# Normalised rows held in PSUM banks 2 and 3 while the next unit's mixing uses four banks

## The diff under test

Before the dots of every unit, ACT copies `normed` into two PSUM banks: banks 2 and 3 in units 1 and 2 and for the rest of unit 0 (from row 20 on), banks 0 and 1 in unit 3. All dots read that copy. Mixing of units 1 to 3, which used banks 0 to 5, is moved to banks 0, 1, 4 and 5. So products that had banks of their own now follow each other through the same bank, with waits between: the second half of the S5 input waits until the first has been read, S5's output waits for the copies of the low-rank products, the score pairs stand elsewhere, and the pair products are read in two parts. All four tables of ROWS_BY are new. The counts of gathered rows, dots, row sums and weight loads stay the same.

```diff
-        "late_t1a": 0, "late_t1b": 0, "late_t1c": 0, "late_id1": 2, "square": 2, "exp0": 13,
-        "gate0": 13, "scale": 14, "exp1": 14, "gate1": 14, "turn": 14, "turned": 17, "bc0": 17,
...
+        "late_t1a": 0, "late_t1b": 6, "late_t1c": 6, "late_id1": 8, "square": 8, "exp0": 10,
+        "gate0": 16, "scale": 16, "exp1": 16, "gate1": 17, "turn": 17, "turned": 17, "bc0": 17,
...
-            return (quad(6), quad(7)) if n == 0 else ((quad(3), quad(4)), (quad(2), quad(5)))[hf]
+            return (quad(6), quad(7)) if n == 0 else (quad(4), quad(5))
...
-            return ((2, 3), (4, 5)) if n else ((2, 5), (6, 7))
+            return ((4, 5), (1, 1)) if n else ((2, 5), (6, 7))
+
+        def mask_at(n, par):
+
+            return 2 * par if n else 0
...
+        def lora_out(n):
+
+            return (quad(4)[:, 0:2, :], quad(5)[:, 0:2, :], quad(4)[:, 2:4, :]) if n else tuple(quad(i)[:, 0:2, :] for i in (2, 5, 3))
...
+        def level_banks(n, k):
+
+            return ((k - 1) % 2, k % 2, (k - 1) % 2) if n else (0, 1, 2)
...
-        hb_psum = {0: bank_all[:, 6:8, :], UNITS - 1: bank_all[:, 0:2, :]}
-        HB_COPIES = {0: 2, UNITS - 1: 4}
+        HB_BANKS = ((6, LEAD), (2, ROWS)), ((2, ROWS),), ((2, ROWS),), ((0, ROWS),)
+        HB_COPY = {(0, 0): 0, (0, 1): 1, (1, 0): 2, (2, 0): 3, (3, 0): 4}
...
-        def dot_in_psum(n, q):
-
-            return n == UNITS - 1 or n == 0 and q < LEAD
+        def hb_copy(n, q):
+
+            return int(n == 0 and q >= LEAD)
+
+        def hb_view(n, i):
+
+            b0 = HB_BANKS[n][i][0]
+            return bank_all[:, b0:b0 + 2, :]
...
-            def normed_copied(n):
+            def normed_copied(n, c=0):
 
                 act.wait_ge(f_h, n + 1)
+                if n:
+                    row_used(act, ROWS * (n - 1) + max(DOTS_AT))
                 for i in range(2):
-                    A_(hb_psum[n][:, i, :], normed[:, n % 2, 512 * i:512 * i + 512], ACT.Copy).then_inc(hb_ok, 1)
+                    A_(hb_view(n, c)[:, i, :], normed[:, n % 2, 512 * i:512 * i + 512], ACT.Copy).then_inc(hb_ok, 1)
...
-                if n == UNITS - 1:
-                    normed_copied(n)
+                normed_copied(n, int(n == 0))
...
-                        if kind == 0 and dot_in_psum(n, q):
-                            if q == 0:
-                                dve.wait_ge(hb_ok, HB_COPIES[n])
-                            ins = stt(row2, row2, 1.0, hb_psum[n], ALU.mult, ALU.mult, accum_out=dots[:, slot:slot + 1])
-                        elif kind == 0:
-                            ins = stt(row, row, 1.0, hb, ALU.mult, ALU.mult, accum_out=dots[:, slot:slot + 1])
+                        if kind == 0:
+                            c = hb_copy(n, q)
+                            if q == c * LEAD:
+                                dve.wait_ge(hb_ok, 2 * HB_COPY[n, c] + 2)
...
+                            ins = stt(row2, row2, 1.0, hb_view(n, c), ALU.mult, ALU.mult, accum_out=dots[:, slot:slot + 1])
...
+            def cleared(b):
+
+                none, ident4 = cum[:, 0, 0:1].broadcast_to([P, P]), ident[:, :].unsqueeze(1).broadcast_to([P, 4, P])
+                mm(quad(b), none, ident4, start=True, stop=False)
...
-                def s5_to_model(half_):
-
-                    if half_:
-                        pe.wait_ge(x_mid, 3 * n - 1)
-                    else:
-                        pe.wait_ge(mix_s, n + 1)
-                        pe.wait_ge(tok_ok, n + 1)
+                def s5_to_model():
+
+                    pe.wait_ge(mix_s, n + 1)
+                    pe.wait_ge(tok_ok, n + 1)
                     w = chunk(n, "out2").rearrange("p (k c) -> p k c", c=D_MODEL)
-                    for k in range(2):
-                        last = mm(bank[5][:, :], glu_o[:, k, :], w[:, k, 512 * half_:512 * half_ + 512], start=k == 0, stop=k == 1)
-                    last.then_inc(chunk_done if half_ else x_half, 1)
+                    for half_ in range(2):
+                        for k in range(2):
+                            last = mm(bank[4 + half_][:, :], glu_o[:, k, :], w[:, k, 512 * half_:512 * half_ + 512], start=k == 0, stop=k == 1)
+                        last.then_inc(chunk_done if half_ else x_half, 1)
...
                 def s5_input(hf):
 
                     pe.wait_ge(u4_ok, n + 1)
+                    if n and hf:
+                        pe.wait_ge(z_ok, 2 * n + 1)
...
-                    if n == 0:
+                    if n:
+                        pe.wait_ge(lora_ok, n + 1)
+                    else:
...
+                        pe.wait_ge(x_mid, 3 * n)
                     elif n:
                         pe.wait_ge(exp_ok, 2 * n + 1)
+                        pe.wait_ge(aT_ok, 2 * n + 1)
...
+                    upper, lower = slice(0, 64), slice(64, P)
+                    products = [(nb[0], 0, "km", "al", upper), (nb[1], 0, "km", "al", lower), (nb[0], 2, "bm", "rp", upper), (nb[1], 2, "bm", "rp", lower)]
+                    products[2:2] = [(kb[0], mask_at(n, 0), "km", "rp", upper)]
+                    products.append((kb[1], mask_at(n, 1), "km", "rp", lower))
+                    for b, at, left, right, ps_ in products:
+                        if at == mask_at(n, 0) and b == kb[0]:
+                            pe.wait_ge(masked, n + 1)
+                        elif b == kb[1]:
+                            pe.wait_ge(mats_out, 2 * n)
+                        for pr in range(2):
+                            last = mm(quad(b)[:, at + pr, :], rw[left][ps_, pr, :], rw[right][ps_, pr, :], start=True, stop=True)
+                        if b == kb[0]:
+                            last.then_inc(mats_out, 1)
...
-                to_eight(n, "bc0", 2)
+                to_eight(n, "bc0", 4)
...
-                        s5_to_model(1)
+                        score_pair(0)
+                    if k == 4:
+                        score_pair(1)
```

More of the change, by code:

```diff
@@ L361, in score_banks @@
             kv, at = P * (n % TILES + 1), 256 * pairs[0] if n == 0 else 0
-            return bank[3 + m if n else (4, 3)[m]][:, at:at + 2 * kv * len(pairs)].rearrange("p (a k) -> p a k", k=kv)
+            return bank[4 + m if n else (4, 3)[m]][:, at:at + 2 * kv * len(pairs)].rearrange("p (a k) -> p a k", k=kv)
         def score_bank(n, g):
@@ L389, in v_bank, with kk_spread, s5_at, solve_bank @@
         def v_bank(n):
-            return 3 if n else 5
+            return 5
         def mask_banks(n):
-            return ((2, 3), (4, 5)) if n else ((2, 5), (6, 7))
+            return ((4, 5), (1, 1)) if n else ((2, 5), (6, 7))
[3 more added lines that the diff above has]
+            return (quad(4)[:, 0:2, :], quad(5)[:, 0:2, :], quad(4)[:, 2:4, :]) if n else tuple(quad(i)[:, 0:2, :] for i in (2, 5, 3))
+        def kk_spread(n):
+            return quad(4 if n else 2)[:, 0:2, :]
+        def s5_at(n):
+            return 2 * P if n else 0
+        def level_banks(n, k):
+            return ((k - 1) % 2, k % 2, (k - 1) % 2) if n else (0, 1, 2)
+        def solve_bank(n):
+            return 1 if n else 2
+        def state_bank(n):
+            return 0 if n else 2
+        def bonus_sums(n):
+            return quad(0)[:, 2:4, :] if n else quad(2)[:, 0:2, :]
+        def attend_bank(n):
+            return 4 if n else 3
+        def o_bank(n):
+            return 5 if n else 4
+        def turn_bank(n, i):
+            return i if n else 2 + i
         def tok_bank(n):
@@ L405, in key_bank @@
         def key_bank(n, i):
-            return ((0, 1, 4, 5) if n else (0, 4, 5, 0))[i]
+            return ((4, 5, 4, 5) if n else (0, 4, 5, 0))[i]
         def s5_bank(n):
@@ L790, in lora @@
                     for b in range(2):
-                        own.add(A_(rw["ep"][:, b, :], bank[2][:, P * b:P * b + P], ACT.Tanh, scale=0.5,
+                        own.add(A_(rw["ep"][:, b, :], lora_out(n)[0][:, b, :], ACT.Tanh, scale=0.5,
                                    bias=half[:, 2 * layer + b:2 * layer + b + 1]))
-                        own.add(A_(rw["a"][:, b, :], bank[5][:, P * b:P * b + P], ACT.Tanh, scale=0.5,
+                        own.add(A_(rw["a"][:, b, :], lora_out(n)[1][:, b, :], ACT.Tanh, scale=0.5,
                                    bias=half[:, 4 + 2 * layer + b:4 + 2 * layer + b + 1]))
                     act.wait_ge(s_act, own.count)
-                    A_(rw["g"][:, :, :], quad(3)[:, 0:2, :], ACT.Copy).then_inc(lora_ok, 1)
+                    A_(rw["g"][:, :, :], lora_out(n)[2], ACT.Copy).then_inc(lora_ok, 1)
                     act.wait_ge(lora_ok, n + 1)
@@ L838, in s5_root @@
                     act.wait_ge(gss_ps, n + 1)
-                    A_(norm_columns("s5"), bank[s5b][:, 0:1], ACT.Sqrt, bias=eps[:, 0:1], scale=1.0 / 256).then_inc(norm_sd, 1)
+                    A_(norm_columns("s5"), bank[s5b][:, s5_at(n):s5_at(n) + 1], ACT.Sqrt, bias=eps[:, 0:1], scale=1.0 / 256).then_inc(norm_sd, 1)
                     act.wait_ge(norm_sd, norm_count(n, "s5"))
```

(151 more changed lines are left out.)

65 lines of the change are left out of this document (26 added, 39 removed), and 82 rows, old and new, of the table ROWS_BY.

## The computation

```python
for l in range(DEPTH):
    h = rms_norm(x, norm_mix[l])
    cols = h @ w_in[l]
    y_a = diff_attention(...)      # 4 heads, chunk-causal
    y_b = s5_mixer(...)            # diagonal complex state space, GLU
    y_c = rwkv7_mixer(...)         # delta-rule state, decay
    x = x + concat([y_a, y_b, y_c]) @ w_out[l]
    x = x + peer_ffn(rms_norm(x, norm_ffn[l]), ...)

# peer_ffn, for a block hb of 128 tokens
expert = ...                       # 8 heads x top 16 of 16384, per token
u_sel = jnp.take(u_tab, expert, axis=0)
act = gelu(einsum('thkd,td->thk', u_sel, hb))
v_sel = jnp.take(v_tab, expert, axis=0)
out = einsum('thk,thkd->td', gate * act, v_sel)
```

## Baseline

| what | value |
|---|---|
| median of three runs | 1765.9 us (1763.79 to 1768.39) |
| the profiled execution: its time, its span | 1759.76 us, 1757.9 us |
| PE, DVE, POOL, ACT busy | 1355.5, 1344.9, 1131.7, 406.1 us |
| DMA packets of the indirect queue, share of 16 engines | 79.9% of the span, 537.72 MB |
| DMA packets of the direct queue | 15.5%, 99.92 MB |
| mean DMA rate over the span | 364 GB/s |
| granted PE clock | 0.89 |

### Its profile

How to read it: one execution, slowest core, us unless ns; L and a number is a source line. 1 busy time by engine, 2 the same in 40 slices (tenths; PEclk the granted TensorE clock), 3 DMA queues, 4 the chain that set the end, 5 groups by cost and what they waited for, 6 DMA issues and landing times. The chain is left out here.

```text
span 1757.9 us, 18086 instructions
## 1 busy us (share of the span) xinstructions
PE 1355.5 (77%) x5530; PEld 786.1 (45%) x5530; DVE 1344.9 (77%) x3359; ACT 406.1 (23%) x984; POOL 1131.7 (64%) x1043
## 2 busy tenths in 40 slices
PE   7997797687799498687987689878678747655667
PEld 6776443355365363345564364445346412212222
DVE  8958899784788987886767989977568686766653
ACT  5432123133112131333211222323111211001000
POOL 1006576775757775776757767777576766666764
PEclk9998898898889699898998799999898869888779
DMA  9489999998999999998999999999899999999998
GB/s 279 145 271 359 349 405 370 402 339 306 372 408 398 374 400 406 350 365 328 367 407 406 403 396 406 409 379 344 338 374 409 365 376 359 377 363 381 379 362 329
DMA packets 202147, 639.62 MB, mean 364 GB/s; under 512 B 22666, under 2 KB 39940, under 8 KB 202052
## 3 DMA queue, kind: packets, MB, share of 16 engines
q0 software_dynamic: 147728, 537.72, 79.9%
q1 hardware_dynamic: 49628, 99.92, 15.5%
q10 hardware_dynamic: 4696, 0.83, 0.2%
HBM read 637.35 MB, written 1.05 MB: 363 GB/s over the span
## 5 line engine op out<-in xcount | busy, mean ns | idle before, releaser
L683 POOL DMA_INDIRECT arena<-in_peer_u_dram,expert x512 | 573.1, 1119 | 324.1 <-issue 144.9
L683 POOL DMA_INDIRECT arena<-in_peer_v_dram,expert x512 | 550.9, 1076 | 273.6 <-issue 141.4
L2785 PE MATMUL bank<-arena,diag 128*128 128x512 f32 x768 | 444.5, 663 | 201.0 <-DMA arena<-in_peer_v_dram,expert 106.2
L2066 DVE SCALAR_TENSOR_TENSOR arena<-arena,normed 128x1024 f32<-128x1024 f32 x364 | 434.9, 1224 | 61.4 <-DMA arena<-in_peer_u_dram,expert 42.9
L2788 PE MATMUL bank<-arena,diag 128*128 128x512 f32 x768 | 426.4, 639 | 0.3 <-issue 0.3
L2785 PEld LDWEIGHTS bank<-arena,diag 128*128 128x128 f32 x768 | 144.2, 208 | 387.5 <-issue 340.5
L2788 PEld LDWEIGHTS bank<-arena,diag 128*128 128x128 f32 x768 | 158.7, 207 | 209.5 <-issue 209.5
L2064 DVE SCALAR_TENSOR_TENSOR arena<-arena,bank 128x1024 f32<-128x1024 f32 x148 | 175.6, 1219 | 89.9 <-DMA arena<-in_peer_u_dram,expert 53.9
L1181 ACT ACTIVATE diag<-ident,weight 128x128 f32<-128x128 f32 x384 | 130.7, 392 | 298.7 <-DVE weight L2083 102.5
L2077 DVE SCALAR_TENSOR_TENSOR x<-arena,weight,x 128x1024 f32<-128x1024 f32 x96 | 123.5, 1287 | 13.0 <-DMA arena<-in_peer_v_dram,expert 8.9
L2147 PE MATMUL bank<-h_cm,wring 128*128 128x128 f32 x768 | 100.9, 291 | 14.1 <-issue 8.6
(11 more groups left out here) (500 smaller groups left out, 1545.3 us busy)
## 6 DMA issues: line engine op xcount, KB each, us to landing
wring<-in_w_in_dram SPq DMA_DIRECT2D x40, 1024.0 KB
wring<-in_peer_w_q_dram SPq DMA_DIRECT2D x25, 1024.0 KB
wring<-in_w_out_dram SPq DMA_DIRECT2D x16, 1024.0 KB
arena<-in_peer_u_dram,expert POOLq DMA_INDIRECT x512
arena<-in_peer_v_dram,expert POOLq DMA_INDIRECT x512
arena<-in_peer_w_q_dram SPq DMA_DIRECT2D x7, 1024.0 KB, 10.4
wring<-in_w_in_dram SPq DMA_DIRECT2D x4, 512.0 KB
x<-in_x_dram SPq DMA_DIRECT2D x2, 512.0 KB, 7.5
```

The source lines that it names most:

```text
L683: nc.gpsimd.indirect_dma_start(out=rows[g % RING], out_offset=None, in_=tables[kind], in_offset=bass.IndirectOffsetOnAxis(ap=expert[:, n % ...
L2066: ins = stt(row, row, 1.0, hb, ALU.mult, ALU.mult, accum_out=dots[:, slot:slot + 1])
L2785: half = mm(bank[6][:, :], d, row[:, 0:512], start=first, stop=end)
```

## Forecast, written ahead of the run

The prediction took the gathered rows to bound the kernel, with only a few per cent of idle DMA to win. Its terms, -2 for DVE, -14 for POOL and +5 for mixing, summed to -11 us: 1755 us, between 1725 and 1790.

## Measured

The kernel now needs 5.6% more time.

The changed kernel took 1869.18 us (median of ten runs, 1851.96 to 1878.86), the kernel before 1768.75 us beside it. The ratio is 1.0561, with a 95% interval of 1.0515 to 1.0606: slower by about 100 us. The profiled execution took 1865.13 us.

A forecast was written before the change was run, and what follows sets the result against it.

The forecast's parts named there:

- DVE gains next to nothing from PSUM, about 2 us.: DVE's dots: 1224 ns with tokens in SBUF, 1219 ns in PSUM, so 364 dots save about 2 us.
- Gathers get shorter when the dots read PSUM, by 0.09 us each, 70 us of POOL.: POOL's gathers: 1.09 us beside SBUF dots, 1.00 us beside PSUM dots; over 768 gathers of units 0 to 2, some 70 us.
- A fifth of that lies on the path, so 14 us are gained.: Gathers hold 229 us of the chain, a fifth of their 1124 us, so a fifth of POOL's 70 us counts: 14 us.
- Mixing in four banks costs 5 us.: Mixing steps that share a bank and stand in PE's queue ahead of row sums: an estimated loss of 5 us.
- The strongest rival I gave: PE stalls longer at shared banks, POOL's gain off the path: about 1797 us, or 1780 with half; any slower outcome 0.30.
- The tables of places had no term in the sum.: The sum counted DVE's dots, POOL's gathers and bank-sharing mixing steps; the new tables of step places got no figure.

## Afterwards

### Why the prediction was wrong

The forecast was 1755 us, 0.6% faster than the 1765.9 us known then, between 1725 and 1790; measured were 1869 us, 5.6% slower. Two causes carry the measured loss: the new places of the steps, and the quicker stream of gathers that the operand in PSUM brings. With the new tables of step places alone, the kernel before became 2.1% slower (1789.3 us, interval 1.4 to 2.8%). And with the whole change but the dots of units 0 to 2 reading SBUF again, the ratio fell from 1.0561 to 1.0266: the operand in PSUM costs 2.9% there. Mixing in four banks alone was 1.0023 of before, within its interval of no change. Put in one after the other, the places make 1.0208, the banks beside them 1.0266/1.0208, which is no more than the noise, and the operand 1.0561/1.0266. In another order the shares are others, as said below.

- **DVE gains next to nothing from PSUM, about 2 us.** Right: a dot takes 1217 ns with all operands of that kind, 1219 to 1224 ns before.
- **Gathers get shorter when the dots read PSUM, by 0.09 us each, 70 us of POOL.** The mechanism is right, and its size was under-estimated: over all units a gather took 1.10 us before and 0.99 us after, and POOL's busy time fell by 113 us, 0.15 us for each gather of units 0 to 2. The stretch whose 1.00 us I took for gathers beside dots out of PSUM begins 34 us before the first gather of unit 3; the gathers of unit 3 alone took 0.96 us. With the one operand put back in SBUF the gathers went back to 1.10 us. The Trainium skill, "SBUF — State Buffer", section "SBUF: two separate sides", says that a DVE operation with two SBUF inputs and a GpSimd operation that reads SBUF exclude each other from a shared port pair. The trace agrees, with 1.10 and 0.99 us, so far as gathers are longer beside such dots; that this port is the reason, no run here shows by itself.
- **A fifth of that lies on the path, so 14 us are gained.** This is the step that failed, and in its sign. Gathers held 13% of the chain, and I took this share for a price. The chain share says who was last, not that an earlier row would be used earlier. The rows were limited by what PE and DVE freed and by the DMA engines, and the quicker gathers ran into a full ring: POOL's waits for slots grew by 222 us. What shows it is that slowing POOL down helped: with a memset of 0.14 us ahead of each gather in units 0 to 2 the changed kernel fell from 1.056 to 1.030 of before, with every second one to 1.043. With the full delay POOL's waits for PE and DVE fell from 374 to 190 us; 105 us of these 184 are the memsets' own time, and the span of the profiled execution fell by 70 us.
- **Mixing in four banks costs 5 us.** Right as far as can be measured: 1.0023 of before is 4 us, with an interval from -5 to 13 us. The strongest rival I gave, PE stalling at the shared banks while the gain of POOL is off the path, with 1797 us, named the right side and was right about POOL, but had the wrong cause and not a third of the loss.
- **The tables of places had no term in the sum.** This step failed too: they cost 2.1% alone, some 37 us. In the last 48 gathers of unit 0, PE was idle for 10 of 26 us and then had 284 matmuls in 47 us, with the row sums of unit 0 behind them; these gathers took 96 us instead of 82. That is 14 of the 21 us by which unit 0 grew in the profiled execution; unit 1 grew by another 10 us, and why was not traced. Over the whole span POOL's waits for PE's sums hardly grew (97.3 us instead of 95.8), those for DVE's dots did (103.3 us for both kinds of dot instead of 60.6). The table of unit 0 fits this: the steps `vara` to `q6`, from the last normalisation of the mixing to the seventh query product, had stood before rows 185 to 232 and stand before rows 207 to 227 after.

The two effects seem to feed each other. The operand in PSUM cost 1.4% with the old places (1.0162/1.0023) and 2.9% with the new ones. The difference of 1.5% is only a little more than the intervals of the four ratios make together, an estimated 1.2%.

How the quick stream does its harm is seen in the traces, but not settled. In a stretch of unit 1 of the changed kernel, 622 to 635 us, with gathers unbroken at 1.24 us and 410 GB/s from the DMA engines at its start, PE, DVE and ACT started instructions a microsecond or more apart without a named wait; once the stream stopped, they ran normally. From the first gather of unit 0 to the first of unit 3 these three engines were all idle at once for 52 us before, 107 us after, and 56 us with the dots reading SBUF again: the 51 us between the last two are about the operand's 2.9%, some 52 us. That says where the time lies, not what stops the engines. With the old places the operand adds none of it (51 us), though that kernel is 1.6% slower than before, so its loss lies elsewhere. A full DMA alone is not enough: before, at 496 to 506 us, PE was busy all 10 us beside 408 GB/s.

One candidate is late instructions. The Trainium skill, "Runtime: NRT & Kernel Launch", section "Instruction fetch mechanics", says that each engine fetches its instructions over a DMA queue of its own, mostly hidden. The trace speaks against late instructions here: the profile has two instruction queues, and neither has a packet between 622 and 635 us, while the engines crept, nor before they were back at full pace. What else held them is open.

### What to carry to other kernels

An engine that feeds a full ring of buffers gains nothing by being quicker, and may do harm, as here: before paying for its speed, delay it a little and see whether the time rises. A table that moves steps of the next stage among the rows of this one is a change of its own; count the dependent work of each engine per row, before and after, and ask where one engine idles and then has everything at once. Where a change has several parts, time each alone and with the others, since here the operand, which cost 1.4% with the old places, and the places, which cost 2.1% alone, made 5.6% together.

### What was not expected of the hardware

- A longer gap between indirect DMAs, 1.35 us instead of 1.24 us, made the kernel 2.5% faster (1.0298/1.0561), though POOL did more work.
- PE, DVE and ACT, and now and then POOL, start instructions slowly together, with up to 3.1 us of idle time between two matmuls, without a wait that the trace names; from 622 to 635 us no instruction packet is under way either.
- A change of one DVE operand from SBUF to PSUM left DVE's time at 1.22 us and changed that of another engine's instruction by 10%.
